# Leaving out the unread matmuls between the stages of the second layer

**Trace summary.** The page is one execution under the profiler, slowest core; times in us unless marked ns, Lnnn a source line. Parts: engine busy times, 40 slices in busy tenths (PEclk is TensorE's granted clock), DMA queues, the critical chain, the costliest instruction groups (busy, mean ns, idle before and its releaser), DMA issues.

```text
span 746.8 us, 9632 instructions; the slowest of 8 cores (743.6 to 746.8 us)
## 1 busy us (share of the span) xinstructions
PE 731.1 (98%) x3790; PEld 502.2 (67%) x3790; DVE 370.8 (50%) x521; ACT 303.2 (41%) x570; POOL 224.2 (30%) x182
## 2 busy tenths in 40 slices
PE   6999999999999999999999999999999999999997
PEld 4888888766777787878896566666666466543333
DVE  4374878157376316740145787664555673320002
ACT  4123343266589104222423576664555662301001
POOL 3887657610244565996460000000000000000000
PEclk8999999999999999999999999999999999988887
DMA  8442223210011133347362896665666789999950
GB/s 259 158 138 89 86 92 102 91 57 1 30 56 57 64 142 140 114 142 253 103 208 86 258 321 219 201 214 171 226 228 221 244 286 313 341 345 342 338 206 14
DMA packets 23540, 129.86 MB, mean 174 GB/s; under 512 B 3060, under 2 KB 4296, under 8 KB 11592
## 3 DMA queue, kind: packets, MB, share of 16 engines
q1 hardware_dynamic: 22464, 127.00, 50.4%
q10 hardware_dynamic: 1032, 2.25, 1.1%
HBM read 128.90 MB, written 0.26 MB: 173 GB/s over the span
## 4 chain that ended last, share of the span: by engine, by line
PE 90%; ACT 4%; DVE 3%; DMA 1%; issue 0%; ACTq 0%; SPq 0%; DVEq 0%
PE PS L1361 21%; PE PS L1346 14%; PE PS L898 5%; PE PS L899 5%; PE PS L900 5%; PE PS L938 3%; PE PS L939 3%; PE PS L940 3%; PE PS L895 2%; PE PS L1032 2%; PE PS L1030 2%; PE PS L1031 1%; PE PS L1082 1%; PE PS L1067 1%; DMA X<-in_x 1%; PE PS L1105 1%
## 5 line engine op out<-in xcount | busy, mean ns | idle before, releaser
L789 POOL TENSOR_TENSOR W_lo<-W_raw,W_hi 128x1024 fp32r<-128x1024 f32 x53 | 133.7, 2523 | 4.4
L898 PE MATMUL PS<-A,W_hi 128*128 128x512 f32 x184 | 71.9, 391 | 0.1
L900 PE MATMUL PS<-A,W_hi 128*128 128x512 f32 x184 | 71.6, 389 | 0.0
L899 PE MATMUL PS<-A,W_lo 128*128 128x512 f32 x184 | 71.6, 389 | 0.0
L786 POOL TENSOR_TENSOR HOLD<-HOLD 1x1 f32<-1x1 f32 x57 | 16.0, 281 | 155.8 <-PE PS L1153 63.5
L2751 DVE TENSOR_TENSOR WB_lo<-RING_OWN,WB_hi 128x1024 fp32r<-128x1024 f32 x41 | 49.4, 1222 | 16.1 <-ACT WB_hi L2060 14.6
L787 POOL TENSOR_SCALAR W_hi<-W_raw 128x1024 fp32r<-128x1024 f32 x53 | 55.4, 1045 | 0.0
L2060 ACT ACTIVATE WB_hi<-RING_OWN 128x1024 fp32r<-128x1024 f32 x41 | 42.8, 1043 | 0.0
L898 PEld LDWEIGHTS PS<-A,W_hi 128*128 128x128 f32 x184 | 34.5, 188 | 8.7 <-DVE A L2348 0.8
L1793 ACT ACTIVATE HOLD_ACT<-HOLD_ACT 1x1 f32<-1x1 f32 x88 | 17.5, 199 | 54.3 <-PE PS L1346 42.3
L900 PEld LDWEIGHTS PS<-A,W_hi 128*128 128x128 f32 x184 | 34.5, 188 | 7.2
(11 more groups left out here) (476 smaller groups left out, 1581.5 us busy)
## 6 DMA issues: line engine op xcount, KB each, us to landing
RING_OWN<-in_wide_weights SPq DMA_DIRECT2D x37, 1024.0 KB, 7.0
W_raw<-in_weights SPq DMA_DIRECT2D x53, 512.0 KB, 3.3
RING_LATE<-in_wide_weights SPq DMA_DIRECT2D x18, 1024.0 KB, 7.0
RING_LAST<-in_wide_weights SPq DMA_DIRECT2D x10, 1024.0 KB, 18.6
W_raw<-in_wide_weights SPq DMA_DIRECT2D x7, 1024.0 KB, 7.1
X<-in_wide_weights SPq DMA_DIRECT2D x6, 1024.0 KB, 7.0
MIXED<-in_wide_weights SPq DMA_DIRECT2D x6, 1024.0 KB, 9.9
RING_MORE<-in_wide_weights SPq DMA_DIRECT2D x6, 1024.0 KB, 16.2
```

What stands on the lines that cost most here:

```text
L789: pool.tensor_tensor(W_lo[:, s, :], raw, W_hi[:, s, :].bitcast(F32), ALU.subtract).then_inc(w_lo, 1)
L898: pe.matmul(PS[:, bank, :], W_hi[:, slot, w], hi[:, kk, :], start=first, stop=False)
L899: pe.matmul(PS[:, bank, :], W_lo[:, slot, w], hi[:, kk, :], start=False, stop=False)
L900: done = pe.matmul(PS[:, bank, :], W_hi[:, slot, w], lo[:, kk, :], start=False, stop=last)
```

**Timings so far.**

- time, median of 2 runs: 748.53 us
- the profiled execution's own time: 748.66 us
- its span on the slowest core: 746.8 us
- spans of the 8 cores: 743.6 to 746.8 us
- mean granted TensorE clock of the 8 cores: 0.970 to 0.974
- TensorE busy: 731.1 us (98%)
- VectorE, ScalarE, GpSimd busy: 370.8, 303.2, 224.2 us
- attention of the last layer to the end of `out3`: about 632 to 651.3 us
- norm 2, then `up1` and `down1`: to 655.8 us, then to 727.6 us

**Task.**

```python
# attention of 16 query heads over 4 key/value heads, window 128, with a sink per head
q = partial_rope(x @ w_q + b_q, pos)
scores = where(valid, q @ k^T * 64 ** -0.5, -inf)
m = maximum(max(scores), sink)
e = exp(scores - m)
probs = e / (sum(e) + exp(sink - m))
x = layer_norm(ALPHA * x + (probs @ v) @ w_o + b_o, mix_ln_g, mix_ln_b)      # norm 2
x = layer_norm(ALPHA * x + square(relu(x @ w_up)) @ w_down, mlp_ln_g, mlp_ln_b)  # norm 3
x = x + sigmoid(x @ ple_w_gate + ple_b_gate) * (p @ ple_w_proj)
```

**Modification.** The helper and its seven calls (the one in the loop runs twice) are left out; nothing is put in their stead.

```diff
-            def keep_warm(bank, n):
-
-                for _ in range(n):
-                    pe.matmul(PS[:, bank, 0:SEEN], IDENT_B[:], WINDOW_MASK_B[:], start=True, stop=True,
-                              skip_group_check=True)
-
...
                 own_residual(ROUNDS["out3"], own_tokens)
                 for g in range(2):
                     back_bank, own_bank = TURNED3_BANKS[g]
-                    keep_warm((5, 7)[g], (20, 5)[g])
                     pe.wait_ge(shared3, g + 1)
...
                     mm.then_inc(probs_turned, 1)
-                keep_warm(1, 10)
                 pe.wait_ge(probs_back, 2)
...
             window_attention()
-            keep_warm(6, 7)
             pair_stats(2)
-            keep_warm(6, 16)
             turn_own_norm(2)
-            keep_warm(6, 4)
             mlp1()
-            keep_warm(6, 7)
             pair_stats(3)
```

**Estimate beforehand.** From the last layer's attention on, TensorE was taken to bound the kernel, except in short softmax and layer norm stretches on VectorE and ScalarE. Sum: 748.5 - 0.1 + 3.5 = 752 us, range 747.5 to 757.5.

**Effect.** About level: a run takes 0.46% more time than it did.

The changed kernel takes 752.75 us, the median of 12 runs, against 749.4 us for the kernel before in 11 runs of the same job. The ratio is 1.0046, with a 95% interval of 1.0032 to 1.0059: 3.4 us slower, within 2%. In some executions, whatever the kernel, the cores of one die or of both ran at a lower clock than the others and the time came to as much as 849 us; the ratio leaves these out. The profiled execution took 752.25 us, with a span of 750.4 us on its slowest core (746.8 us before).

What follows compares the result with a forecast made beforehand.

Steps and rivals of the forecast that it cites:

- taking the matmuls away frees some 0.2 us at most: In the attention and around the turned norm, removing the 69 matmuls frees at most some 0.2 us in all.
- the idle times listed: TensorE idle left by the matmuls: 2.2 us from 635.8, about 1 us twice, then 0.8, 1.7, 0.5 us around the norm.
- one fall is likeliest, at the attention, for 3.45 us: One clock fall at the attention, before the output projection: 6.9 us at half speed, costing 3.45 us, giving 752 us.
- a second fall, at the norm, costs 2.6 us: A second fall at the norm, where the clock was already 0.81, costs 2.6 us, giving 754.6 us.
- the gaps are shorter, so that not every wait brings a fall: New gaps are shorter than the sparse stretch from 5 to 10 us, so not every wait need bring a fall.
- a third fall at the last norm would make it 757 us: A third clock fall, at the last norm, would bring the time to about 757 us.
- The strongest way to a faster kernel: A rest just ahead of about 650 us puts off the 0.81 clock: 18 us less, 730.5 us; little expected.

**Why the prediction came near, and where it was wrong.**

**The main cause.** The kernel got 3.4 us slower (ratio 1.0046, interval 1.0032 to 1.0059) because TensorE's granted clock fell to 0.50, its 1.2 GHz level, in two waits that the unread matmuls used to fill: in the attention, and at the layer norm behind `out3` (norm 2). To see each part apart from differences between runs, cores of one kernel were averaged, those with spans of 741 to 753 us. With only the attention's 35 matmuls left out, cores were 1.4 us longer on the mean than in the kernel before, and the clock fell there alone; with only those of the norms left out they were 1.1 us longer and it fell only at norm 2; with all 69 in place but streaming 8 columns in place of 192 they were 3.3 us longer and it fell in both. The Trainium skill, "TensorE: Matmul & The Clock Gate", section "What's actually happening", says that the throttled clock is the default state and that activity releases it. The trace agrees: 0.50 from the sparse stretch on, and 1.00 again in the dense products behind it.

**The step that taking the matmuls away frees some 0.2 us at most.** Right. Their only cost would have been their place in TensorE's queue, and they ended before what they stood ahead of was released. The clearest sign is the one core of the changed kernel whose clock did not fall in the attention: from the first transposes of the probabilities to the end of `out3` it took 13.1 us, where cores of the kernel before took 13.1 to 13.4 us. Of the idle times listed, 2.2, about 1, about 1, 0.8, 1.7 and 0.5 us, the second came out as 0.6 us and the others as said.

**The step that one fall is likeliest, at the attention, for 3.45 us.** This is the step that failed, and the total (752 us predicted, 752.75 us measured) came near partly by luck: one fall too few and a size taken from elsewhere made up for each other. There are two falls, and the second is the surer one: norm 2 has it on all 8 cores of the profile, the attention on 7. On the slowest core the two stages took 5.5 us more than on the same core before, and that core's span was 2.7 us below the slowest one's before, which the sum didn't take in. The size was off as well. It was taken from the half-speed time at the kernel's start on one core, 6.9 us, as if a fall had one length. Other cores of that same profile show another: on core 0 of the kernel before, it is 0.34 x 5 / 0.5 = 3.4 us in the first of these two stretches and none in the second; the granted clock is the third number from the end.

```profile
10.00:15.00 5.00, 4.67 (x12) 2.95 (x13) 4.21 (x7) 4.30 (x8) 0.00 (x0) 0.66 0.98 347
15.00:20.00 5.00, 5.00 (x24) 4.00 (x23) 4.69 (x6) 3.76 (x7) 4.54 (x5) 1.00 1.05 328
```

In the attention the fall of the changed kernel is either short, some 3.4 us from about 638 to 641 us, at a cost of 0.8 to 1.0 us, or long, some 10 us from about 638 to 648 us, at 3.6 to 4.2 us. The first transposes tell which. Where all four already run at half speed (1.11 us), or the clock falls while they run (0.82 us on one core), the fall is over before the products with the values. Where they still run at full speed (0.66 us) the fall begins after them, in the sparse stretch that goes on to 641 us, and is held until `out3` has run for some microseconds, or, on one core, there is none.

**The step that a second fall, at the norm, costs 2.6 us.** Too much for most cores. From the end of `out3` to the fifth block of `up1` they take 7.4 to 8.2 us in place of 6.5 us, 0.9 to 1.7 us more, and the slowest core 1.3 us more. On five cores the fall is about 3.4 us long. On the three others it is about 6.8 us, the length that was assumed, and with what it takes from the products that follow it costs them 2.2 to 2.4 us.

**The step that the gaps are shorter, so that not every wait brings a fall, and that a third fall at the last norm would make it 757 us.** The first half is right: with only the seven matmuls ahead of norm 3 left out, TensorE is idle for 0.80 us, the clock stays at 0.81 behind it, and cores are no longer than before.

**The strongest way to a faster kernel: that a rest puts off the clock of 0.81, worth 18 us.** It looked so in the profile of the changed kernel, where cores 2 and 3 keep 1.00 in the dense products to the end and finish 10 to 19 us early. The experiments don't show it to be the change's doing. Pairs of cores escape the clock of 0.81 in the kernel before too: in 2 of 68 pairs in one job and 33 of 68 in another, against 24 of 48 there with the attention's matmuls out. A pair also escapes with every unread matmul up to norm 3 in place. It is worth 13.6 to 14.5 us on the mean of such cores, and as the time is the slowest core's, it helps only when all four pairs escape. That happened in one run (737.8 us) of 12 of the kernel without the attention's matmuls and in one (739.0 us) of 7 of the kernel whose matmuls stream 8 columns, in none of 17 of the kernel before on the same chip and in none of 14 of the changed kernel. The Trainium skill, "TensorE: Matmul & The Clock Gate", section "Seeing it yourself", tells of a peak-current limit that takes the whole die to 13/16 of the clock once three of its cores run dense matmuls. The level agrees, 0.81; the extent doesn't. Here cores 0 and 1 had it while 2 and 3 of the same die, with the same products, did not, so the measurement decides for pairs.

**What stays open.** The two parts, 1.1 to 1.4 us each on the mean of those cores (1.2 to 1.6 us each without pairs that share a die with a longer one), add up to 2.3 to 3.0 us, and the whole is 3.3 us; the standard errors of 0.2 to 0.4 us each leave room for that, and no run was made to split it. What sets the length of a fall, and what decides whether a pair gets the clock of 0.81, wasn't tried.

**What to carry to other kernels.**

A filler that nobody reads has to be judged by the stage behind it, not by its own time: here 69 matmuls that sit in waits cost nothing that shows, and 62 of them keep some 3.4 us. Waits in which TensorE had gaps of 2.2, 0.6 and 0.9 us, or of 0.8, 1.7 and 0.5 us, with little work between them, halved the clock of the products behind, the first on seven of eight cores and the second on all, while a single gap of 0.8 us amid dense work did not. In this kernel it pays to fill the first kind, with matmuls that stream, and not the second. In a program on eight cores read such an effect core by core, since here the same wait cost one core nothing and another 4.2 us, and the slowest one sets the time.

**What the runs showed of the hardware.**

- The same wait brings falls of different length on different cores of one execution: none, about 3 us or about 10 us in the attention, with 13.1, 13.9 to 14.1, and 16.9 to 17.3 us for the same stage. The Trainium skill, "TensorE: Matmul & The Clock Gate", section "What's actually happening", says of the warm-up at a kernel's start that it varies from run to run with the phase at which the work meets the clock gate. The profile shows a spread of the same kind among its eight cores; that the phase is its cause here, no run shows.
- Presence isn't activity: 20 matmuls of 8 columns in 0.66 us, with their weight loads, did not hold the clock that 20 of 192 columns in 1.82 us held.
- The clock of 0.81 comes and stays away by pairs of cores, in the same dense f32 products: in none of the 376 pairs of cores in the runs compared here did one core take less than 741 us and the other more. It costs 13.6 to 14.5 us of about 747. A fall to 0.50 in between doesn't end it: core 0 of the changed kernel went from 0.81 to 0.50 and back to 0.81 at about 661.5 us.
